# Gathering rows for two experts at a time in the first group of a routed mixture of experts

### What does this kernel compute?

```python
logits = (xt @ w_router + b_router)
top_v, top_i = lax.top_k(logits, 4)
gates = softmax(top_v)
# for every expert e, over the tokens that chose it:
gu = x @ w_gu[e] + b_gu[e]            # w_gu[e]: 1024 x 2048
gate, up = split(gu, 2)
gate = minimum(gate, 7.0);  up = clip(up, -7.0, 7.0)
hid = (up + 1.0) * (gate * sigmoid(1.702 * gate))
y = hid @ w_dn[e] + b_dn[e]           # w_dn[e]: 1024 x 1024
out[token] += gate_of(token, e) * y
```

### What was edited?

Three things change. The rows of group 0 are gathered for its experts 0 and 1 first (all eight chunks, with 128 streaming columns in place of 256); a third chunk stands ahead of expert 0, and the other five between its units. Experts 2 and 3 of group 0 get theirs behind expert 1 in two pieces of four chunks (`gather_second`). Group 1's gather leaves experts 0 and 1, and stands behind experts 2 and 3 with four chunks each.

```diff
+        HALF_Q = QUAD // 2
+        def gathered(g, j):
+            return j + 1 if g == 0 else QUAD * g + 2 + j + 1
+        def sel_made(g):
+            return NT + 1 + g
...
             def copy_gathered(g, j):
-                act.wait_ge(xg_done, QUAD * g + j + 1)
+                act.wait_ge(xg_done, gathered(g, j))
+                n = HALF_Q if g == 0 else QUAD
                 bank = XG_BANK[j] if g == 0 else 2
-                act.copy(xsT[g % 2][:, 2 * j:2 * j + 2].rearrange("p c x s -> p (c x s)"), ps[:, bank, :]).then_inc(xs_copied, 1)
+                act.copy(xsT[g % 2][:, 2 * j:2 * j + 2, 0:n, :], ps[:, bank, 0:2 * n * SLOTS].rearrange("p (c x s) -> p c x s", c=2, x=n)) \
+                    .then_inc(xs_copied, 1)
+            def copy_second(i):
+                act.wait_ge(xg_done, QUAD + i + 1)
+                act.copy(xsT[0][:, 4 * i:4 * i + 4, HALF_Q:QUAD, :], ps[:, 2, :].rearrange("p (c x s) -> p c x s", c=4, x=HALF_Q)) \
+                    .then_inc(xs_copied, 1)
...
                 act.copy(hidT, ps[:, 3, :]).then_inc(hT_copied, 1)
-                if e + QUAD < E:
+                if e == 1:
+                    copy_second(0)
+                if e in (2, 3):
+                    for j in range(2):
+                        copy_gathered(1, 2 * (e - 2) + j)
+                if e >= QUAD and e + QUAD < E:
                     copy_gathered(e // QUAD + 1, e % QUAD)
                 if e % 2 == 1:
                     act.wait_ge(st_done, e // 2 + 1)
                     act.copy(selT[:], ps[:, 3, 0:T]).then_inc(st_copied, 1)
+                if e == 1:
+                    copy_second(1)
...
+            def gather_second(i):
+                pe.wait_ge(sel_ready, NT + 1)
+                pe.wait_ge(xs_copied, QUAD + i)
+                w = HALF_Q * SLOTS
+                for c in range(4):
+                    for t in range(NT):
+                        ins = mm(ps[:, 2, c * w:(c + 1) * w], tok[:, t, (4 * i + c) * P:(4 * i + c + 1) * P],
+                                 sel[:, t, HALF_Q:QUAD].rearrange("p x s -> p (x s)"), t == 0, t == NT - 1)
+                ins.then_inc(xg_done, 1)
...
-            for c in range(2):
+            for c in range(3):
                 gather_chunk(0, c)
...
-                        for k in (2, 3) if c == 0 else (4, 5) if c == 1 else (6, 7):
+                        for k in (3,) if c == 0 else (4, 5) if c == 1 else (6, 7):
                             gather_chunk(0, k)
...
-                if e == 0:
-                    for k in range(2):
-                        gather_chunk(1, k)
                 pe.wait_ge(hid_ready, e + 1)
...
-                if e and g + 1 < E // QUAD:
-                    gather_chunk(g + 1, 2 * j)
+                if e < QUAD:
+                    ahead, later = ((), (), (0, 1), (4, 5))[e], ((), (), (2, 3), (6, 7))[e]
...
+                if e == 1:
+                    gather_second(0)
+                for c in ahead:
+                    gather_chunk(g + 1, c)
                 if e >= 2:
                     combine_half(e // 2 - 1, e % 2)
-                if e and g + 1 < E // QUAD:
-                    gather_chunk(g + 1, 2 * j + 1)
+                for c in later:
+                    gather_chunk(g + 1, c)
                 if e % 2 == 1:
...
                     ins.then_inc(st_done, 1)
+                if e == 1:
+                    gather_second(1)
...
             for t in range(NT):
-                dve.tensor_tensor(sel[:, t], iota1[:, 0:SLOTS].unsqueeze(1).to_broadcast([P, QUAD, SLOTS]),
-                                  rankp[:, t, 0:QUAD].unsqueeze(2).to_broadcast([P, QUAD, SLOTS]),
+                dve.tensor_tensor(sel[:, t, 0:HALF_Q], iota1[:, 0:SLOTS].unsqueeze(1).to_broadcast([P, HALF_Q, SLOTS]),
+                                  rankp[:, t, 0:HALF_Q].unsqueeze(2).to_broadcast([P, HALF_Q, SLOTS]),
                                   ALU.is_equal).then_inc(sel_ready, 1)
...
             dve.tensor_reduce(gate_e[:], gated.rearrange("p t k e -> p t e k"), AX_X, ALU.add).then_inc(gate_done, 1)
+            dve.tensor_tensor(sel[:, :, HALF_Q:QUAD], iota1[:, 0:SLOTS].unsqueeze(1).unsqueeze(1).to_broadcast([P, NT, HALF_Q, SLOTS]),
+                              rankp[:, :, HALF_Q:QUAD].unsqueeze(3).to_broadcast([P, NT, HALF_Q, SLOTS]),
+                              ALU.is_equal).then_inc(sel_ready, 1)
```

More of the change, by code:

```diff
@@ L1218, in gather_chunk @@
                     if g:
-                        pe.wait_ge(xs_copied, QUAD * g + j)
+                        pe.wait_ge(xs_copied, gathered(g, j) - 1)
                     if j == 0 and g:
-                        pe.wait_ge(sel_ready, g + NT)
+                        pe.wait_ge(sel_ready, sel_made(g))
                     if j == 1 and g == 0:
@@ L1224, in gather_chunk @@
                 bank = XG_BANK[j] if g == 0 else 2
-                w = QUAD * SLOTS
+                n = HALF_Q if g == 0 else QUAD
+                w = n * SLOTS
                 for t in range(NT):
@@ L1229, in gather_chunk @@
                     ins = mm(ps[:, bank, (c % 2) * w:(c % 2 + 1) * w], tok[:, t, c * P:(c + 1) * P],
-                             sel[:, t].rearrange("p x s -> p (x s)"), t == 0, t == NT - 1)
+                             sel[:, t, 0:n].rearrange("p x s -> p (x s)"), t == 0, t == NT - 1)
                 if c % 2 == 1:
                     ins.then_inc(xg_done, 1)
+            def gather_second(i):
[7 more added lines that the diff above has]
+                ins.then_inc(xg_done, 1)
             def combine(p, c, bank):
@@ L1261, in gate_up @@
                 if e % QUAD == 0 and c % 2 == 0:
-                    pe.wait_ge(xs_copied, e + c // 2 + 1)
+                    pe.wait_ge(xs_copied, gathered(e // QUAD, c // 2))
+                if e == HALF_Q and c == 0:
+                    pe.wait_ge(xs_copied, QUAD + 2)
                 for b in range(2):
@@ L1320, in _ @@
                 ins.then_inc(hT_done, 1)
-                if e and g + 1 < E // QUAD:
-                    gather_chunk(g + 1, 2 * j)
+                if e < QUAD:
+                    ahead, later = ((), (), (0, 1), (4, 5))[e], ((), (), (2, 3), (6, 7))[e]
+                elif g + 1 < E // QUAD:
+                    ahead, later = (2 * j,), (2 * j + 1,)
+                else:
+                    ahead, later = (), ()
+                if e == 1:
+                    gather_second(0)
+                for c in ahead:
+                    gather_chunk(g + 1, c)
                 if e >= 2:
                     combine_half(e // 2 - 1, e % 2)
-                if e and g + 1 < E // QUAD:
-                    gather_chunk(g + 1, 2 * j + 1)
+                for c in later:
+                    gather_chunk(g + 1, c)
                 if e % 2 == 1:
@@ L1746, in _ @@
                         dve.wait_ge(st_done, 2 * g)
[L1747 removed]
+                    dve.wait_ge(sel_ready, sel_made(g))
                     dve.wait_ge(gate_done, 1)
@@ L1750, in _ @@
                                       ALU.mult).then_inc(selg_ready, 1)
[L1751 to L1754, removed]
+                if e == HALF_Q or e >= QUAD and e % QUAD == 0 and e + QUAD < E:
+                    g = e // QUAD
+                    dve.wait_ge(selg_ready, g + 1)
+                    dve.wait_ge(xg_done, gathered(g, QUAD - 1) if g else QUAD + 2)
+                    select(g + 1)
                 dve.wait_ge(u_used, used(e, KD - 1))
```

### What does the profiler show before the change?

The page is one execution under the profiler, slowest core; times in us unless marked ns, Lnnn a source line. Parts: engine busy times, 40 slices in busy tenths (PEclk is TensorE's granted clock), DMA queues, the critical chain, the costliest instruction groups (busy, mean ns, idle before and its releaser), DMA issues.

```text
span 1226.9 us, 12714 instructions
## 1 busy us (share of the span) xinstructions
PE 1173.2 (96%) x5440; PEld 564.1 (46%) x5441; DVE 278.3 (23%) x508; ACT 183.1 (15%) x314; POOL 22.9 (2%) x45
## 2 busy tenths in 40 slices
PE   8999999899999999999999999999999999999997
PEld 6767686434344444443333333333333343433365
DVE  3166832211121121112111211121112111111144
ACT  3151141211011010101010101010101111111132
POOL 4002000000000000000000000000000000000000
PEclk8999999999999999999999999999999999999998
DMA  9452569879999999999999999999999999999941
GB/s 225 120 154 76 148 182 415 342 294 417 417 416 417 417 416 417 417 417 417 417 417 417 417 417 417 416 418 417 416 418 417 418 417 417 418 417 417 413 181 40
DMA packets 125777, 437.68 MB, mean 357 GB/s; under 512 B 9740, under 2 KB 58008, under 8 KB 92920
## 3 DMA queue, kind: packets, MB, share of 16 engines
q1 hardware_dynamic: 122144, 434.02, 89.4%
q10 hardware_dynamic: 3304, 2.55, 0.7%
q0 software_dynamic: 272, 0.28, 0.1%
HBM read 432.08 MB, written 4.72 MB: 356 GB/s over the span
## 4 chain that ended last, share of the span: by engine, by line
PE 55%; DMA 40%; DVE 2%; ACT 2%; issue 1%; SPq 0%; ACTq 0%; DVEq 0%
PE ps L897 52%; DMA ring<-in_w_dn 37%; DMA vmask<-in_w_dn 2%; PE ps L1319 1%; PE ps L1331 1%; DMA vec_rows<-in_gn_hgrn 0%; ACT wst L811 0%; PE ps L910 0%; DVE ring L1516 0%; SPq L558 0%; DVE ring L1601 0%; DVE ring L1526 0%; DVE wst L1827 0%; DVE hT L1829 0%; ACT wst L866 0%
## 5 line engine op out<-in xcount | busy, mean ns | idle before, releaser
L897 PE MATMUL ps<-ring,wst 128*64 128x512 f32 x888 | 209.3, 600 | 27.9 <-DMA ring<-in_w_dn 27.2
L897 PE MATMUL ps<-ring,aT 128*64 128x512 f32 x952 | 208.8, 593 | 0.8 <-ACT aT L804 0.8
L897 PE MATMUL ps<-ring,s 128*64 128x512 f32 x840 | 186.8, 593 | 1.2 <-DMA ring<-in_w_gu 1.1
L897 PEld LDWEIGHTS ps<-ring,wst 128*64 128x64 f32 x888 | 58.7, 136 | 170.0 <-issue 99.7
L1756 DVE TENSOR_SCALAR wst<-ps 128x512 f32<-128x512 f32 x32 | 22.1, 691 | 498.8 <-PE ps L897 498.8
L897 PEld LDWEIGHTS ps<-ring,aT 128*64 128x64 f32 x952 | 68.0, 137 | 136.0 <-issue 134.8
L897 PEld LDWEIGHTS ps<-ring,s 128*64 128x64 f32 x840 | 59.9, 137 | 122.3 <-issue 116.7
L897 PE MATMUL ps<-aT,wst 128*128 128x288 f32 x384 | 95.3, 408 | 3.0 <-ACT ring L723 3.0
L823 ACT ACTIVATE wst<-wst 128x512 f32<-128x512 f32 x32 | 20.2, 630 | 501.9 <-DVE wst L1756 501.9
L897 PE MATMUL ps<-sel,tok 128*128 128x256 f32 x384 | 93.1, 381 | 1.0 <-DVE sel L1711 1.0
L897 PEld LDWEIGHTS ps<-aT,wst 128*128 128x128 f32 x384 | 72.3, 190 | 24.0 <-ACT ring L723 3.4
(11 more groups left out here) (265 smaller groups left out, 749.4 us busy)
## 6 DMA issues: line engine op xcount, KB each, us to landing
ring<-in_w_gu SPq DMA_DIRECT2D x224, 1024.0 KB, 21.0
ring<-in_w_dn SPq DMA_DIRECT2D x111, 1024.0 KB, 24.1
vmask<-in_w_gu SPq DMA_DIRECT2D x17, 1024.0 KB, 20.5
wst<-in_w_in SPq DMA_DIRECT2D x28, 512.0 KB, 3.9
acc<-in_w_gu SPq DMA_DIRECT2D x12, 1024.0 KB, 20.3
vmask<-in_w_dn SPq DMA_DIRECT2D x11, 1024.0 KB, 24.2
acc<-in_w_dn SPq DMA_DIRECT2D x6, 1024.0 KB, 21.3
ring<-in_w_ple_gate SPq DMA_DIRECT2D x4, 1024.0 KB, 18.6
```

The source lines that it names most:

```text
L897: return pe.matmul(o, lhsT, rhs, start=start, stop=stop, skip_group_check=True)
```

### What were the times without the change?

| | us |
|---|---|
| median of 3 runs | 1232.19 (1230.56 to 1234.51) |
| the profiled execution | 1228.64 |
| its span, first to last instruction | 1226.9 |
| PE busy | 1173.2 (96%) |
| DVE, ACT, POOL busy | 278.3, 183.1, 22.9 |
| mean granted clock of TensorE | 0.994 |
| DMA over the span | 437.68 MB, 357 GB/s |

### Did it help?

About level: a run takes 0.2% more time than it did.

| | us |
|---|---|
| before, median of 12 runs | 1231.30 (1228.53 to 1234.51) |
| changed, median of 12 runs | 1233.05 (1231.43 to 1236.96) |
| ratio of the times | 1.002, interval 1.0012 to 1.0028 |
| profiled execution of the changed kernel, its span | 1236.96, 1235.2 |

The changed kernel is slower by 1.5 to 3.5 us. That is inside the 0.3% within which the forecast said "same", and inside the range, but it is no zero: the interval lies on the slower side of 1.

A forecast was written before the change was run, and what follows sets the result against it. The prediction took the time until weights stream without a hole, plus the stream, as the bound. Load 58, issued 2.07 us later, would land at 352.1 us as before, so -0.1 us: median 1232.1, range 1228.4 to 1236.3.

The forecast's parts named there:

- "same": Outcome for the whole kernel: time within 0.3%, 3.7 us, of no change; chance 0.75.
- the range: The 8-in-10 range for the median time: 1228.4 to 1236.3 us, its upper end taking in narrow products at 0.160 us.
- Load 58 binds: First load to wait for expert 4: its issue, plus 5.0 us, limits the gain to 2.1 us unless PE arrives earlier.
- the hole at 231.6 to 264.2 us: Experts 0 and 1: DMA share 0.68 of 32.6 us, 10.4 us lost, while PE is busy throughout.
- the 2.1 us of queue at load 58: Ahead of expert 4: 7.1 us to land less 5.0 on an empty queue, work beyond what keeps the queue fed.
- The whole shift of 6.6 us, the faster rival: Expert 0's earlier end reaches the kernel's end: all landings behind load 24 move 6.6 us, median 1225.6; chance 0.08.
- The sum up to load 58: PE's work and waits until expert 4: -0.10 - 0.77 + 0 + 2.64 + 0.30 = +2.07 us.
- its gain of 0.10 for `sel`: Ahead of the first gather: half-wide DVE `sel` instructions let PE start 0.10 us earlier, between nothing and 0.18.
- The narrow products: Group 0's gather: 96 instructions at 0.116 us replace 48 at 0.2325, difference nothing, bounds -0.5 to +4.2 us.
- The two rows: Earlier profile rows for narrow products: 0.111 us each in a run of 16, 0.160 in six between other shapes.
- load 46, forecast 0.7 us earlier: First load to wait for expert 3: issued at 312.8 us, landing at 317.8 in place of 322.0.
- "It lands 5.0 us behind its issue, and the kernel gains nothing": At expert 4: load 58 issued at 347.1 us lands at 352.1, as before; the kernel gains about 0.1 us.

The follow-up runs named there:

- e6: Changed kernel with group 0's second-half pieces placed in PE's waits at the ends of experts 0 and 1; 1228.66 us against 1231.60, ratio 0.9986.
- e7: e6 with the `b_dn` products also moved from pair 0 to pair 10, behind expert 4; 1225.10 us against 1231.60 for before, ratio 0.9952.
- e8: Changed kernel with only the `b_dn` products moved from pair 0 to pair 10; 1227.36 us against 1231.60 for before, ratio 0.9970.
- e11: Kernel before with only the `b_dn` products moved from pair 0 to pair 10; 1231.60 us against 1231.51, ratio 0.9995.
- e12: e2 with the `b_dn` products moved from pair 0 to pair 10; 1231.77 us against 1231.51 for before, ratio 1.0001.
- e1: Changed kernel run once more with no edit, for a second profile; 1233.71 us against 1230.89 for before, ratio 1.0023.
- e10: Kernel before with group 1's chunk 7 computed once more behind expert 3, 1.4 us of PE work; 1232.84 us against 1231.51, ratio 1.0005.
- e2: Kernel before with only group 1's gather moved to experts 2 and 3, group 0 still wide; 1237.56 us against 1230.89, ratio 1.0058.
- e3: Changed kernel with the first piece of group 0's second half moved from expert 1 to expert 0's end; 1233.25 us against 1230.89 for before, ratio 1.0017.
- e9: Kernel before with group 1's chunk 7 computed four more times behind expert 3, 5.6 us of PE work; 1235.43 us against 1231.51, ratio 1.0028.

### Why was the prediction right in its mechanism and wrong in its sign?

**Load 58 binds: right.** The forecast rested on reading two places, not one: the hole at 231.6 to 264.2 us, and the 2.1 us of queue at load 58. Load 24 was indeed issued about 6.0 us earlier (37.1 us behind the first gather before, 32.7 - 1.6 now; 6.6 forecast), load 58 found an empty queue, and of the gain nothing reached the end. e6, e7, e8, e11 and e12 each bear that out. The whole shift of 6.6 us, the faster rival, is what e7 shows (5.9), once 7 us of other work are out of the way.

**The sum up to load 58: right but for one term.** From the first gather, load 58 is issued at 126.4 - 1.6 - 122.3 = +2.5 us. The forecast had +2.07, or +2.17 when counted from the first gather, because its gain of 0.10 for `sel` falls ahead of it (there the wait is 0.88 in place of 1.02). The narrow products were put at nothing. At full clock the six runs of them take 2.17 + 0.87 + 1.53 + 1.53 + 2.68 + 2.85 = 11.63 us, and 11.16 was forecast: +0.5. The pace depends on the run's length: 0.145 us each in a run of 6, 0.128 in one of 12, 0.112 to 0.119 in one of 24. The two rows had pointed the same way, 0.111 in a run of 16 and 0.160 in one of 6; the forecast took the long run's pace for the short runs too. For the same reason load 46, forecast 0.7 us earlier, is issued at 92.4 - 1.6 = 90.8, just as before.

**"It lands 5.0 us behind its issue, and the kernel gains nothing": the mis-sized step.** Load 58 landed 5.2 us (5.0 in e1) behind its issue, so up to here the kernel had lost 0.4 to 0.6 us. The forecast held that all landings behind it follow as before. They don't: from load 58 to load 70 it takes 30.1 to 30.5 us where the queue holds, and 31.5 to 32.9 in the seven profiles where it ran dry at load 58. That is 1.5 us more in the changed kernel and 2.8 in e1, and the sum, 2.2 and 3.3 us, agrees with what was measured (2.5 and 2.8). The 0.4 to 0.6 us alone lie under both measured intervals, which begin at 1.5 and 1.4. The same pair of loads in the trace, 1 MB each, by the first and by the last of the 16 parts to land, in us of each trace:

| | 58, first and last part | 70, first and last part |
|---|---|---|
| before | 349.9, 352.1 | 380.0, 382.2 |
| changed | 357.7, 358.5 | 388.1, 390.1 |

Before, the parts of a load land over 2.2 us, here as there. In the changed kernel all 16 engines had stopped, start load 58 together and land it within 0.8 us; twelve loads later the slowest is 2.0 us behind the first again. The first parts took 30.4 us for the twelve loads (30.1 before), the last 31.6 (30.1). In e1 it took 30.9 and 32.9: there a larger part, 0.8 us, is common to all 16. So the 5.0 us of the earlier trace rows for load 24 is the price of a load whose parts land together, and "7.1 - 5.0 = 2.1 us to spare" counted as spare what is mostly this spread. Before, the first part of load 58 landed 4.9 us behind its issue, against 4.4 for that of load 24: the engine furthest ahead had only 0.5 us of queue left. e10 issues load 58 1.3 us later, well within the 2.1, and by its trace 1.1 us of it show.

The traces also show when the spread returns: in one step, and in one of the 16 parts. The profile's queue q8 ("instruction") moves a packet of 16 KB about every 28 us, which takes about 1.1 us. In the changed kernel one starts at 373.1 us (DMA view, window 373.0 to 373.2):

```profile
q8 instruction: 1, 0.02, 33.4%
```

Up to load 64 the last part lands 0.9 us behind the first; load 65 has one part at 2.0 us and the others still within 0.9. In each of the seven profiles that ran dry the step comes at the first load that is complete after such a packet has ended, and that load's last part lands 2.6 to 4.4 us behind the packet's start (positions from the first gather, in us):

| | packet starts | step at load | last part behind the first, before and after it |
|---|---|---|---|
| changed | 146.2 | 65 | 0.9, 2.0 |
| e1 | 146.3 | 64 | 1.6, 2.9 |
| e2 | 134.1 | 59 | 0.6, 2.0 |
| e3 | 146.8 | 65 | 0.6, 2.1 |
| e6 | 141.6 | 65 | 0.9, 2.1 |
| e9 | 155.2 | 67 | 0.7, 1.8 |
| e10 | 154.5 | 68 | 1.0, 1.6 |

In the kernel before, such a packet starts at 153.0, and from load 69 on, which is complete 4.0 us behind it, one more part lands 2.1 us behind the first; but another was 2.2 us behind already, so the last part doesn't move. On this reading a full queue has engines that earlier packets have put behind, and the next packet, if it hits another engine, costs nothing; a queue that has run dry starts even, and the next packet costs it again. That the packet is the cause is read from these times, seven out of seven; the trace doesn't name its engine, and no run moved a packet, so it isn't shown by an experiment.

**The chances.** Within 0.3% held 0.75 and is where the ratio lies, and 1233.05 lies in the range; neither speaks for the forecast's sum, whose centre was -0.1 us and whose own upper side was only +0.5 for waits. That 1233.05 is so near the forecast 1232.1 is in part luck: the median of before was 1232.19 with 3 runs and is 1231.30 with 12. A queue that runs dry was treated as free beyond its own length; with the whole 2.1 us that the queue held at load 58 taken as its cost, the forecast's own range would have reached +2.6.

### What carries over to other kernels?

When a prefetch ring feeds the kernel, look not only at the hole but at every later load that waits for a far-off point of the compute stream, and compare its issue-to-landing time with that of a load on an empty queue: what lies between is all that an earlier fix can gain, and less than it seems. Work that is moved to close one hole must not go ahead of the next such point; look instead for work that can go behind it (here `b_dn`: nothing alone, 6 us with the change). Before a filler is moved out of a wait, look for what it hides at both places: two chunks of gather hid 2.4 us at expert 0, and two 1.4 us at expert 1.

### What did the runs show of the hardware?

- A DMA queue of 1 MB loads that ran dry cost 1.4 to 2.8 us beyond the idle time over the next dozen loads (31.5 to 32.9 us in place of 30.1). Between a third and nearly all of it is one engine that falls 0.6 to 1.5 us further behind in one step, each time at the first load that is complete after a 16 KB packet of the instruction queue (table above; read from seven traces, not tried).
- Runs of full 128 x 128 fp32 products with 128 columns go at 0.112 to 0.145 us per instruction, the shorter the run the slower; wide ones at 0.2325.
- TensorE's clock was granted at 0.50 (1.2 GHz) for 3.4 us as the first gather began, behind a wait of 0.88 to 1.02 us, in 11 of 14 profiles (from 220.00 to 226.88 us of the changed kernel PE was busy for 4.29 of 6.88 us, in short products between waits of 1.20, 0.44 and 0.88 us), and after other waits of PE: in e2 and e12 behind 2.39 us, in e3 behind 1.40 us. In the changed kernel, e1 and e8 the same 2.39 us wait was followed by full clock. Each stretch cost about 1.6 us, and profiles of programs that are the same up to that place differ in it. Two single profiles can't be compared until it is taken out.
